# Feed-forward gate/up as seven 2x2 block products over 256 tokens, down projection as three chunks of seven

**Profiler page.** The page is one execution under the profiler, slowest core; times in us unless marked ns, Lnnn a source line. Parts: engine busy times, 40 slices in busy tenths (PEclk is TensorE's granted clock), DMA queues, the critical chain, the costliest instruction groups (busy, mean ns, idle before and its releaser), DMA issues.

```text
span 2233.3 us, 25027 instructions
## 1 busy us (share of the span) xinstructions
PE 2204.4 (99%) x10154; PEld 1772.9 (79%) x10154; DVE 1061.1 (48%) x1658; ACT 762.1 (34%) x978; POOL 1009.5 (45%) x323
## 2 busy tenths in 40 slices
PE   8999999999999999999999999999999999999998
PEld 7768888888777778888888888888886767888887
DVE  6535035456377451445557431435558525035455
ACT  2553233332344332333322232323323662233331
POOL 4124445554333343554555643545635334445453
PEclk9999999999999999999999999999999999999999
DMA  4223333332221232333323322333415213333332
GB/s 180 76 76 126 115 113 136 105 114 102 94 76 76 76 113 76 132 132 119 112 109 117 115 105 84 132 132 113 137 62 173 83 41 128 118 113 132 114 114 74
DMA packets 38434, 242.70 MB, mean 109 GB/s; under 512 B 4264, under 2 KB 5416, under 8 KB 11824
## 3 DMA queue, kind: packets, MB, share of 16 engines
q1 hardware_dynamic: 35712, 236.21, 29.8%
q10 hardware_dynamic: 2608, 4.88, 0.8%
HBM read 238.41 MB, written 2.67 MB: 108 GB/s over the span
## 4 chain that ended last, share of the span: by engine, by line
PE 95%; DVE 3%; ACT 2%; issue 0%; POOL 0%; DMA 0%; SPq 0%; DVEq 0%; ACTq 0%
PE bank L1184 18%; PE bank L1186 17%; PE bank L1185 17%; PE bank L1474 5%; PE bank L1475 5%; PE bank L1476 5%; PE bank L1234 4%; PE bank L1236 4%; PE bank L1235 4%; PE bank L1373 2%; PE bank L1378 2%; PE bank L1374 2%; PE bank L1273 1%; PE bank L1717 1%; PE bank L1688 1%; PE bank L1295 1%
## 5 line engine op out<-in xcount | busy, mean ns | idle before, releaser
L992 POOL TENSOR_TENSOR wlo<-raw,whi 128x2048 fp32r<-128x2048 f32 (+4 forms) x152 | 713.7, 4700 | 566.1 <-ACT whi L579 566.1
L1184 PE MATMUL bank<-XH,whi 128*128 128x512 f32 x1717 | 676.5, 394 | 1.7 <-DVE dK L1951 0.9
L1186 PE MATMUL bank<-XH,wlo 128*128 128x512 f32 x1717 | 669.0, 390 | 0.0
L1185 PE MATMUL bank<-XL,whi 128*128 128x512 f32 x1717 | 668.3, 389 | 0.0
L1184 PEld LDWEIGHTS bank<-XH,whi 128*128 128x128 f32 x1717 | 322.3, 188 | 84.6 <-issue 17.0
L579 ACT CAST whi<-raw 128x2048 fp32r<-128x2048 f32 (+4 forms) x152 | 288.7, 1901 | 293.8 <-PE bank L1184 164.3
L1186 PEld LDWEIGHTS bank<-XH,wlo 128*128 128x128 f32 x1717 | 322.2, 188 | 68.0
L1185 PEld LDWEIGHTS bank<-XL,whi 128*128 128x128 f32 x1717 | 322.5, 188 | 64.3
L1029 POOL TENSOR_TENSOR AL<-AS,AH 128x1024 fp32r<-128x1024 f32 x40 | 123.6, 3091 | 345.0 <-ACT AH L628 345.0
L2103 DVE TENSOR_TENSOR HF<-sil,bank 128x512 f32<-128x512 f32 x56 | 38.5, 688 | 458.2 <-PE bank L1186 458.2
L1474 PE MATMUL bank<-whi,AH 128*128 128x512 f32 x448 | 174.3, 389 | 0.0
(11 more groups left out here) (298 smaller groups left out, 2879.2 us busy)
## 6 DMA issues: line engine op xcount, KB each, us to landing
raw<-w_ffn_gu SPq DMA_DIRECT2D x88, 1024.0 KB, 4.9
raw<-w_ffn_st SPq DMA_DIRECT2D x56, 1024.0 KB, 4.9
GB<-gb SPq DMA_DIRECT2D x8, 1024.0 KB, 7.0
raw<-w_ffn_dn SPq DMA_DIRECT2D x8, 1024.0 KB, 5.1
raw<-w_diff_in SPq DMA_DIRECT2D x6, 1280.0 KB, 5.7
raw<-w_ev_in SPq DMA_DIRECT2D x6, 1024.0 KB, 4.9
raw<-w_od_in SPq DMA_DIRECT2D x4, 1536.0 KB, 7.1
raw<-w_mla_pair SPq DMA_DIRECT2D x4, 1088.0 KB, 5.6
```

The lines of the kernel that those rows point to most:

```text
L992: pool.tensor_tensor(wlo[:, off:off + size], raw[:, off:off + size], whi[:, off:off + size].bitcast(F32), ALU.subtract).then_inc(lo_ready, 1)
L1184: release(pe.matmul(out, whi[:, off:off + P], xh, start=start, stop=False))
L1185: pe.matmul(out, whi[:, off:off + P], xl, start=False, stop=False)
L1186: return pe.matmul(out, wlo[:, off:off + P], xh, start=False, stop=stop)
```

**Starting point.**

- time, median of 3 runs: 2235.36 us (2235.17 to 2236.49)
- span of the profiled execution: 2233.3 us
- TensorE matmul busy: 2204.4 us (99%), 10154 matmuls
- TensorE weight load busy: 1772.9 us (79%)
- VectorE busy: 1061.1 us (48%)
- ScalarE busy: 762.1 us (34%)
- GpSimd busy: 1009.5 us (45%)
- granted TensorE clock: full in all 40 slices

**Computes.**

```python
def swiglu(x, w_in, w_out):            # x: (1, 512, 1024)
    h = x @ w_in                       # w_in: (1024, 5632)
    return (jax.nn.silu(h[..., :D_FF_2]) * h[..., D_FF_2:]) @ w_out   # w_out: (2816, 1024)
...
x = layer_norm(ALPHA_2 * x + swiglu(x, ffn_w_in[layer], ffn_w_out[layer]), ln_ffn_g[layer], ln_ffn_b[layer])
```

**Modification.** Gate and up of the 19 hidden tiles from the fourth on (`FIRST_W` = 3) are the two block columns of a 2x2 by 2x2 block product (depth halves 0:512 and 512:1024, token halves 0:256 and 256:512), computed with seven block products instead of eight (the Winograd form). The four weight blocks come in two loads; VectorE makes four sums of them (`first_sums`, `second_sums`) and, once for each network, four sums of the activations (`XF` is a float32 copy of the transposed activations that ScalarE adds in the normalization). Each product (`quad`) streams 256 tokens and most are chained in PSUM: ScalarE copies a partial result out of a bank, TensorE goes on adding to it, and VectorE puts the corners together from copies and banks. The down projection is done over the first 18 hidden tiles in three chunks of depth 3 instead of two of depth 4, with chained block products as well, so that each product is added to one quadrant of X instead of up to two; 4 tiles are left for plain products instead of 6. Rings of raw and split weights grow and are placed by a schedule.

```diff
-CHUNK = 8
-REST = HIDDEN - 2 * CHUNK
+CHUNK = 6
+CHUNKS = 3
+DEPTH = CHUNK // 2
+REST = HIDDEN - CHUNKS * CHUNK
+FIRST_W = 3
+NW = HIDDEN - FIRST_W
+NST = 7 * CHUNKS
+QUARTER = 512
+TOK = 256
-DOWN = (2, 4)
+DOWN = (2, 2)
+ST_A = {j: [j - 6] for j in range(6, 12)}
+ST_B = {}
+ST_A[12], ST_B[12] = [6], [7]
+for _j in range(13, 18):
+    ST_A[_j] = [_j - 5]
+for _j, _q in ((18, 13), (19, 15), (20, 17), (21, 19)):
+    ST_A[_j], ST_B[_j] = [_q], [_q + 1]
...
@@ scalar: layer_norm, for each of 8 halves @@
+                        if plain:
+                            act.copy(XF[:, 4 * d:4 * d + 4, t * P:(t + 1) * P],
+                                     bank[banks[(2 * t + d) % 4]][:].rearrange("p (k q) -> p k q", q=P)).then_inc(xf_ready, 1)
...
@@ tensor @@
-            def strassen(q):
-                for r in range(2):
-                    for k in range(4):
...
-                    ins.then_inc(acc_done, 1)
+            def strassen(f, q, r):
+                b, rows = (4 if i in (0, 2, 4, 5) else 6) + r, slice(r * P, (r + 1) * P)
+                claim(b)
+                for k in range(DEPTH):
+                    cols = slice(off + k * HALF, off + (k + 1) * HALF)
+                    pe.matmul(bank[b][:], left_hi[:, k, rows], whi[:, cols], start=i in OPENS and k == 0, stop=False, skip_group_check=True)
+                    pe.matmul(bank[b][:], left_lo[:, k, rows], whi[:, cols], start=False, stop=False, skip_group_check=True)
+                    ins = pe.matmul(bank[b][:], left_hi[:, k, rows], wlo[:, cols], start=False, stop=i in CLOSES and k == DEPTH - 1, skip_group_check=True)
...
+            def quad(out, off, xh, xl, start=False, stop=False, skip_group_check=True):
+                for k in range(4):
+                    cols = slice(off + k * P, off + (k + 1) * P)
+                    release(pe.matmul(out, whi[:, cols], xh[:, k, :], start=start and k == 0, stop=False, skip_group_check=True))
+                    pe.matmul(out, whi[:, cols], xl[:, k, :], start=False, stop=False, skip_group_check=True)
+                    ins = pe.matmul(out, wlo[:, cols], xh[:, k, :], start=False, stop=stop and k == 3, skip_group_check=True)
+                ins.then_inc(product_done, 1)
...
+            def step_of(f, j):
+                claim(2 * i)
+                claim(2 * i + 1)
+                pe.wait_ge(lo_ready, LOWS[f, j, "b11"])
+                quad(A, place_of(f, j, "b11"), XH[:, 0:4, FIRST], XL[:, 0:4, FIRST], start=True)
+                pe.wait_ge(lo_ready, LOWS[f, j, "t12"])
+                quad(C, place_of(f, j, "t12"), D5H, D5L, start=True)
+                if j > FIRST_W:
+                    gate_end(f, j - 1)
+                pe.wait_ge(copied, 3 * w - 2)
+                quad(A, place_of(f, j, "t12") + QUARTER, S2H, S2L)
+                for q in ST_A.get(j, ()):
+                    strassen(f, q, 0)
+                    if j in ST_B:
+                        strassen(f, q, 1)
+                pe.wait_ge(lo_ready, LOWS[f, j, "b2"])
+                pe.wait_ge(copied, 3 * w - 1)
+                quad(B, place_of(f, j, "b2") + QUARTER, XH[:, 4:8, FIRST], XL[:, 4:8, FIRST])
+                quad(C, place_of(f, j, "b2"), S4H, S4L, stop=True)
+                pe.wait_ge(t34_lo, w)
+                pe.wait_ge(copied, 3 * w)
+                quad(A, place_of(f, j, "t34") + QUARTER, S3H, S3L)
+                for q in ST_A.get(j, ()) if j not in ST_B else ():
+                    strassen(f, q, 1)
+                for q in ST_B.get(j, ()):
+                    strassen(f, q, 0)
+                    if j == HIDDEN - 1:
+                        gate_end(f, j)
+                    strassen(f, q, 1)
...
@@ vector @@
+            def step_of(f, j):
+                for q in ST_B.get(j - 1, ()):
+                    add_product(f, q, 0)
+                    add_product(f, q, 1)
+                for q in ST_A.get(j - 1, ()) if j - 1 not in ST_B else ():
+                    add_product(f, q, 1)
+                if more:
+                    first_sums(f, j + 1)
+                for q in ST_A.get(j, ()):
+                    low_step(f, q)
+                for q in ST_B.get(j, ()):
+                    block_sum(f, q)
+                    left_sum(f, q)
+                if j > FIRST_W:
+                    gated(f, j - 1)
+                if more:
+                    second_sums(f, j + 1)
+                for q in ST_A.get(j, ()):
+                    add_product(f, q, 0)
+                    if j in ST_B:
+                        add_product(f, q, 1)
+                for q in ST_B.get(j, ()):
+                    low_step(f, q)
+                dve.wait_ge(copied, 3 * w - 2)
+                dve.wait_ge(product_done, PRODUCT[f, j, 3])
+                dve.tensor_tensor(gate[i][:, FIRST], gate[i][:, FIRST], bank[2 * i + 1][:, SECOND], ALU.add).then_inc(corner_done, 1)
+                dve.wait_ge(copied, 3 * w)
+                dve.scalar_tensor_tensor(up[i][:, FIRST], up[i][:, FIRST], -1.0, bank[2 * i + 1][:, FIRST],
+                                         ALU.mult, ALU.subtract).then_inc(corner_done, 1)
+                if more:
+                    low_t34(f, j + 1)
+                for q in ST_A.get(j + 1, ()):
+                    block_sum(f, q)
+                    left_sum(f, q)
+                dve.wait_ge(product_done, PRODUCT[f, j, 7])
+                dve.scalar_tensor_tensor(up[i][:, SECOND], up[i][:, SECOND], -1.0, bank[2 * i][:, FIRST],
+                                         ALU.mult, ALU.subtract).then_inc(corner_done, 1)
```

More of the change, by code:

```diff
@@ L79, with sums_to, left_sums_to, product_counts @@
 OUT = (2048,) * 4
-DOWN = (2, 4)
[L83 to L93, removed]
[6 rows of a table removed]
-SUMS = [i for i, p in enumerate(PRODUCTS) if p[4]]
-LEFT_SUMS = [i for i, p in enumerate(PRODUCTS) if p[2]]
+DOWN = (2, 2)
[6 more added lines that the diff above has]
+    ST_A[_j], ST_B[_j] = [_q], [_q + 1]
+SUM_AT = {1: 1, 2: 2, 4: 3, 5: 4}
+LEFT_AT = {1: 1, 2: 2, 3: 3, 4: 4}
+def sums_to(q):
+    return 4 * (q // 7) + max([n for i, n in SUM_AT.items() if i <= q % 7], default=0)
+def left_sums_to(q):
+    return 4 * (q // 7) + max([n for i, n in LEFT_AT.items() if i <= q % 7], default=0)
+ADDED = (((0, 0), 1), ((1, 1), -1), ((0, 1), -1), ((0, 1), -1), ((1, 1), -1), ((1, 0), 1), ((0, 0), 1))
+FIRST_ADD = (0, 1, 2, 5)
+OPENS = (0, 1, 6)
+CLOSES = (5, 3, 6)
+ST_LOADS = ((0, 0, 1), (1, 1, 4), (3, 2, 4), (2, 5, 6))
+def product_counts():
+    count, n = {}, 0
+    for f in range(4):
+        for j in range(FIRST_W, HIDDEN):
+            for m in (1, 5, 4, 6, 2, 3, 7):
+                if m == 4 and j == FIRST_W:
+                    continue
+                n += 1
+                count[f, j - (m == 4), m] = n
+        n += 1
+        count[f, HIDDEN - 1, 4] = n
+    return count
+PRODUCT = product_counts()
+def prepared_at(q):
+    for j in range(FIRST_W, HIDDEN):
+        if q in ST_B.get(j, ()):
+            return j + 0.55
+        if q in ST_A.get(j + 1, ()):
+            return j + 0.9
+    raise ValueError(q)
+def used_at(q):
+    for j in range(FIRST_W, HIDDEN):
+        if q in ST_A.get(j, ()):
+            return j + (0.8 if not ST_B.get(j) else 0.6)
+        if q in ST_B.get(j, ()):
+            return j + 0.95
+    raise ValueError(q)
 STREAM = [("mla_in", (3072, 3072)), ("mla_pair", (2176,) * 4), ("mla_o", OUT), ("ffn0", None),
@@ L142 @@
[L142 to L152, removed]
-        else:
-            plain += 1
[L155 to L160, removed]
@@ L189, with latest, place, weight_schedule @@
-SEMS = 4
+SEMS = 8
+def latest(taken, off, size):
+    return max((t for t in taken if t[1] < off + size and off < t[1] + t[2]), default=(-1.0, 0, 0, None))
+def place(taken, ring, size, step=512):
+    return min(range(0, ring - size + 1, step), key=lambda o: latest(taken, o, size)[0])
+def weight_schedule():
+    loads, casts = [], []
+    for n, (name, sizes) in enumerate(STREAM):
+        base = 1000.0 * n
+        if sizes is not None:
+            plain = [(base + i, (name, i, size)) for i, size in enumerate(sizes)]
+        else:
+            f = int(name[3])
+            plain = [(base + i, (name + "_gu", i, 2048)) for i in range(FIRST_W)]
+            plain += [(base + t, (name + "_dn", i, HALF * DOWN[i % len(DOWN)])) for i, t in enumerate((21.1, 21.3, 21.7, 22.0))]
+            for j in range(FIRST_W, HIDDEN):
+                loads += [(base + j - 1 + 0.05 * h, "half", (f, j, h)) for h in range(2)]
+                casts += [(base + j - 1 + t, "quad", (f, j, part)) for part, t in (("b11", 0.15), ("t12", 0.3), ("b2", 0.5), ("t34", 0.7))]
+            for c in range(CHUNKS):
+                for part, first, final in ST_LOADS:
+                    loads.append((base + prepared_at(7 * c + first) - 0.01, "st", (f, c, part, base + prepared_at(7 * c + final))))
+            casts += [(base + prepared_at(q), "step", (f, q)) for q in range(NST)]
+        loads += [(t, "plain", unit) for t, unit in plain]
```

(242 more changed lines are left out.)

492 lines of the change are left out of this document (270 added, 222 removed), and 6 rows, old and new, of the table PRODUCTS.

**Outcome.** Slower: a run takes 9.6% more time than it did.

The changed kernel takes 2448.89 us (2447.8 to 2456.25) against 2235.27 us: 1.096 times the time of before, 95% interval 1.095 to 1.098, slower by 214 us.

What follows compares the result with a forecast made beforehand. TensorE, busy throughout the feed-forward stage, was taken to set the end: 60 us fewer matmuls gave 2175 us, and 8 us of step waits plus 7 us of normalization copies gave 2190 us, 8 times in 10 between 2172 and 2222.

Steps and rivals of the forecast that it cites:

- the price of VectorE's work: Feed-forward step with one tile and one down product: VectorE about 11.5 us beside TensorE's 14.1 us, so it fits.
- The four weight sums: VectorE's sums of gate/up weight blocks in such a step: 2048 elements, 3.3 us by the durations of before.
- The product of gate and up: VectorE's gate product in such a step, counted with three corners at 2 us together, by the durations of before.
- a slow end: VectorE's queue delays corners, TensorE idles over 0.8 us in each of 76 steps, 2250 us; slower was given 0.13.
- TensorE's side of the sum: Feed-forward matmuls: gate/up saves 0.72 us a tile, 55 us over 76 tiles; down projection 5 us; together 60 us.
- The extra copies in the normalizations: Eight extra copies in each of four normalizations, put at 7 us over the kernel.
- 60 and 15: Whole kernel: 60 us saved in TensorE's matmuls; new waits of 8 us in the steps and 7 us in normalizations.

**Why the prediction was wrong.**

**The main cause.** The forecast was 2190 us, the time is 2448.9 us, against 2235.3 before. Most of VectorE's new work reads two operands from SBUF, and such an instruction stands still while a GpSimd instruction that reads SBUF runs; GpSimd's instructions wait for VectorE's in the same way. With GpSimd occupied about as long (1176 against 1201 us) but filling its outputs with zeros instead of subtracting, so that these low parts are left out of the result, the same TensorE, ScalarE and VectorE instructions took 2201.3 us: 248 us less. With GpSimd copying from SBUF in place of the fills they took 2412.3 us.

This is what the Trainium skill, page "SBUF — State Buffer", section "Who interferes with whom", says: a DVE instruction with two SBUF inputs contends with a GpSimd instruction that reads SBUF, not with one that only writes. The traces agree: the costliest of VectorE's four weight sums took 2688 ns on average beside GpSimd's subtractions and 686 beside its fills. The section "SBUF: two separate sides" of that page of the Trainium skill adds that whichever instruction starts first gets the ports that the two engines share for its whole length, and the other fully blocks. The traces agree here too: with the weight sums cut down to 16 elements, this one took 1973 ns on average and 161 at the shortest, and in the changed kernel all 143 of these sums and of the products of gate and up that took over 1.5 us ended 0.544 to 0.554 us after the end of a GpSimd instruction.

**Where the argument failed.** The step that failed is the price of VectorE's work: for a step of one hidden tile and one block product of the down projection it was put at about 11.5 us, beside 14.1 us of TensorE, with the conclusion that it fits. The prices were durations from the kernel before, without asking what in them was a wait for GpSimd and whether that would grow. Two terms make 413 of the 475 us that VectorE is busier than in the run with zeros:
- The four weight sums were put at 3.3 us for each tile. By the means they took 1.00 + 1.57 + 2.69 + 1.26 = 6.5 us, and 2.75 us in the run with zeros (286 us over 76 tiles).
- The product of gate and up was put at its old 0.69 us. Before, one of its inputs lay in PSUM and it took 673 to 691 ns each time; the change moves both into SBUF, and it took 2.62 us (the mean of 60; the other 16 took 1.85), against 0.69 and 1.11 in the run with zeros (127 us in all).

Without the waiting the work does fit, with more room than forecast: in the run with zeros VectorE was busy for 27.9 of 40 us, 70% instead of 11.5 / 14.1 = 82%, and in the changed kernel for 39.6. The extra 475 us of VectorE (1932.2 less 1457.4) are 6.2 us for each of 76 tiles. The forecast left 14.1 - 11.5 = 2.6 us of slack, the measured 70% about 4.2 (an estimate, 30% of 14.1). A sign stood in the trace of before. The sum of weight blocks, whose mean of 3275 ns the prediction used, had a spread that the prediction didn't ask for (min/median/max in ns):

```profile
L2042 DVE TENSOR_TENSOR BS<-raw x40: 2281/2285/6690, 292.4 to 2172.0; 128x2048 f32<-128x2048 f32 x40
```

A shortest of 2281 and a longest of 6690 ns for one shape is not a cost, it is a wait. The same trace says for what: the 28 of these sums that took 2281 to 2289 ns began while no GpSimd instruction ran, and the 12 that took 3411 to 6690 began during a GpSimd subtraction and ended 2.15 to 2.16 us after its end. At 48% busy VectorE could afford it. A mean taken from there to a nearly full queue hides the wait, and says nothing of how it grows when the two engines meet more often.

**From VectorE to the end.** The forecast named a slow end (VectorE's queue holds up the corners, TensorE idles over 0.8 us in each of 76 steps, 2250 us). It had the right engine, but as a matter of queue order and not of GpSimd, mostly another wait, and too small a size. TensorE's idle time grew by 195 us, 2.6 us for each of 76 steps. Its waits for corners came to 15.7 us; 155 us stood ahead of the block products of the down projection, and all but 1.4 of these ended 0.1 us after VectorE's low part of the block's weights. The other 20 us are TensorE's busy time (2204.4 to 2224.2 us), though it should have fallen. The lower clock is in it: behind a wait of 6.9 us the granted clock was 0.50 for two stretches of 3 us, and 512-column matmuls started 0.43 us apart instead of 0.23. A mean of 0.970 (0.998 before) means by estimate that the clock stood at half for about 2 * 0.03 * 2448 = 147 us. Less waiting went with more clock from run to run (0.983 with copies, 0.986 with GpSimd's subtractions in pieces, 0.994 with zeros). TensorE is busy for 74 us longer than in the run with zeros (2224.2 against 2150.4), and 52 of them lie in the matmuls of the block products, which stand right behind the waits (644.3 against 592.5 us); how much of the 74 is clock was not measured alone.

**What held.** TensorE's side of the sum: 60 us were to be saved by 84 matmuls of 256 columns at 0.120 us instead of 48 of 512 at 0.225, and by 24 matmuls fewer in the down projection. With most waits gone, in the run with zeros, TensorE's busy time was 54 us less than before (2150.4 against 2204.4), and in the changed kernel 256-column matmuls start 0.12 us apart (330.25, 330.37, 330.49). The extra copies in the normalizations, put at 7 us, cost about that: TensorE's wait for VectorE's low part there grew from 0.8 to 8.5 us. The run with zeros is 34 us under the kernel before by its span (2199.4 against 2233.3): 54 us less busy time and 20 us more idle time, where 60 and 15 were forecast. Of the 20 us, 7.7 are this wait and 5 stand behind the last matmul (13.2 us instead of 8.1); why the end is longer was not looked into.

**Left open.** No complete version was made in which GpSimd doesn't read SBUF beside VectorE; whether one could keep the 33 us that the run with zeros has over the kernel before (2201.3 against 2234.6) isn't known. Cutting GpSimd's subtractions into pieces of 256 columns, with everything computed, gave 2335.7 us: half of the loss came back, and then GpSimd was full (38.2 of 40 us).

**What to carry to other kernels.**

Before work is added to VectorE, sort its instructions by where their inputs lie: here those with one from PSUM cost what the shape says, and those with two from SBUF also cost the rest of whatever SBUF-reading instruction GpSimd is in, and moving an operand from PSUM to SBUF changes the price. Read the shortest and the longest of a group beside its mean: a wide spread for one shape points to a wait, and this one grew as both engines filled up, so their shares of busy time must not be judged one by one. If they have to run side by side, shorter GpSimd instructions shorten each wait, until GpSimd itself runs full.

**What the runs showed of the hardware.**

- A VectorE instruction with two SBUF inputs (512 elements, 0.69 us alone) ended 0.544 to 0.554 us after the SBUF-reading GpSimd instruction in its way, whether it had waited 1 or 2.2 us; 16 elements, 161 ns alone, took up to 2379 ns. With one input in PSUM (512 elements) it took 0.685 us beside GpSimd and 0.679 without.
- It works both ways: GpSimd's 1024-element subtraction took 3.14 us when it began 0.87 us before the end of such a VectorE instruction, and 2.39 at the shortest; its copies of 1024 elements took 1.03 us at the shortest and 1.42 on average.
- GpSimd's fills of SBUF did not delay such instructions: beside them 76 second weight sums took 683 to 694 ns.
- After a wait of 6.9 us TensorE's granted clock was 0.50 of full for at least 5 us of work, with 512-column matmuls 0.43 us apart instead of 0.23.
- 256-column fp32r matmuls, each with a weight load of its own, keep a pace of 0.120 us over long stretches (36 in a row from 333.63 to 337.95 us), 53% of the 0.225 us of 512 columns.
